# A key-side projection over the contraction in two halves, with loads in the order of the halves

## The chip, the cores and the metric

The program runs on the 8 cores of one Trainium2 chip, cores 0 to 3 on one die and 4 to 7 on the other. There is no traffic between the cores: each one reads its inputs from memory and writes its own part of the outputs. The metric is the device time of the slowest core, in microseconds (us); the median of the runs counts.

## The reference, cut to what matters

The reference is one decoder layer with two groups of heads. Before the heads, the input is conditioned and projected:

```
shift, scale, gate = split(silu(c) @ w_ada + b_ada)
h = x * (1 + scale) + shift
z = h @ w_in                      # contraction over D = 1024
ckv, kr, gk, glr = columns of z   # key-side columns, 432 of them
```

The key-side columns are needed for all 1024 tokens on every core: 256 keys of the gated linear attention, 128 latents, 32 rotary columns, 16 gate columns. The query-side columns are needed only for the core's own 128 tokens. Attention over the keys, the gated linear attention with its state, one decode token of its own for each core, the output projection and a layer norm follow.

## The kernel before, in words

Tokens are in T = 8 blocks of 128; the contraction over D is in KT = 8 slices of 128 rows. The token blocks come in turned, `x_T[:, i]` (512 KB each), so that a slice is the stationary side of a matmul. Float32 accuracy is kept with two parts of each operand: `hT_hi`, `hT_lo` of the tokens and `w_hi`, `w_lo` of the weights, three matmuls for each slice.

The scale isn't put on the tokens but on the weights: `w_hi[k] = w_a[k] * sc[k]` (ScalarE, L1166) and `w_lo[k]` is what remains of it (VectorE, L1525). The shift is a row that is added to z afterwards (`shW`, `columns_out`, L1499).

Each engine runs a program written out by hand in one order, and waits on semaphores. Nothing is reordered by a planner: an instruction behind a waiting one waits too. What the front of the program does:

- SyncE (`load`, L362) issues all large loads on one queue, in this order: constants, the scale's weights `w_scale` in four parts of 1 MB (two slices each, all 1024 columns), token block 0, the key-side weights `w_a` in two halves (864 KB each), blocks 1 and 2, `w_shift` in four parts of 1 MB, block 3, small ones, blocks 4 to 7, `sums`, `mask`. Then it waits for the shift's pass (`shift_rows`) and loads `w_c[0]`, `w_c[1]` and the eight `x_tok` blocks.
- TensorE: `rows_of(0, cs, w_scale, ...)` makes the row silu(c) @ w_scale, with the four groups of 32 columns of the array for slices k % 4; `by_columns` turns the row into columns (the fold, 64 matmul records). The row is copied out of the accumulator between the two (`rows_sc`, half by ScalarE and half by VectorE). Then `z_block(i)` for blocks 0 to 2 with 24 matmuls each, the shift's pass, block 3, the shift's fold, block 4, the decode token's pass over `w_a`, half of block 5, the spreading of the shift's row, the other half of block 5, blocks 6 and 7. `z_block(0)` waits for `w_lo_ready` slice by slice. `z_block(6)` and `z_block(7)` take the accumulators of blocks 0 and 1, and wait for their `columns_out`. Turns (`T1`, L446) and the query-side projections (`own`) follow.
- ScalarE: `turned_hi(b)` makes `hT_hi` of a block, in two buffers, so that block b waits for `z_done` of block b - 2. The eight `w_hi` are made after block 0's.
- VectorE: `turned_lo(b)` (L1481), the scale itself (`sc`, L1489), the eight `w_lo`.

The places that the change touches stand below with their line numbers.

Of the kernel before, what the change touches and what calls it, by code (L numbers as in the profile page):

```python
# [11 lines left out]
ALU = mybir.AluOpType  # L12
# [6 lines left out]
D = 1024  # L19
# [115 lines left out]
def hybrid_step(nc, a, o):  # L135

    with ExitStack() as ctx:
# [96 lines left out]
        w_scale = cut(RA, 0, KT, D)  # L234
# [5 lines left out]
        hT_parts = RH_parts[:].rearrange("p (a s k n) -> p a s k n", a=2, s=2, k=KT)  # L240
        hT_hi, hT_lo = hT_parts[:, 0], hT_parts[:, 1]
        w_a = cut(RW, 0, KT, ZW)
        w_hi, w_lo = (cut(RA_parts, KT * ZW * j, KT, ZW) for j in range(2))
# [108 lines left out]

        def z_bank(i):

            return i % 6
# [4 lines left out]
        def _(sp):  # L360
# [7 lines left out]
            for half in range(2):  # L368
                load(w_a[:, 4 * half:4 * half + 4, :], a["w_a"][:, 4 * half:4 * half + 4, :], f"w_a_in{half}")
            for i in range(1, 3):  # L370
                load(x_T[:, i], a["x_T"][:, i], f"x_in{i}")
            for j in range(4):
                load(w_shift[:, 2 * j:2 * j + 2, :], a["w_shift"][:, 2 * j:2 * j + 2, :], f"shift_in{j}")
            load(x_T[:, 3], a["x_T"][:, 3], "x_in3")
            load(g_kv[:], a["kv_norm_g"].to_broadcast([P, KVR]), "g_kv_in")
            load(rope[:], a["rope"].rearrange("p (t a e) -> p t a e", t=T, a=2), "rope_in")
            for i in range(4, T):
                load(x_T[:, i], a["x_T"][:, i], f"x_in{i}")
            load(sums, a["sums"], "sums_in")
            load(mask_in, a["mask"], "mask_in")  # L380
# [3 lines left out]
            for i in list(range(1, T)) + [0]:  # L384
                sp.wait_ge(S("U_lo"), i + 1)
# [3 lines left out]
            sp.wait_ge(S("z_done"), T)  # L389
# [51 lines left out]
        def _(pe):  # L441
# [6 lines left out]
            def rows_of(bank, stationary, w, n, arrived=None, bias=None):  # L448
# [4 lines left out]
                for k in range(KT):  # L453
                    if arrived:
                        pe.wait_ge(S(arrived(k)), 16)
# [20 lines left out]
            def z_block(i, ks=range(KT)):  # L476

                if i >= 6:
                    pe.wait_ge(S("zA_ready"), i - 5)
                out = banks[:, z_bank(i), 0:ZW]  # L480
                pe.wait_ge(S("U_lo"), i + 1)
                for k in ks:
                    if i == 0:
                        pe.wait_ge(S("w_lo_ready"), k + 1)
                    hi, lo = hT_hi[:, i % 2, k, :], hT_lo[:, i % 2, k, :]
                    mm(out, hi, w_hi[:, k, :], start=(k == 0), stop=False)
                    mm(out, hi, w_lo[:, k, :], start=False, stop=False)
                    last = mm(out, lo, w_hi[:, k, :], start=False, stop=(k == KT - 1))
# [1448 lines left out]
```

## Time and profile before

| | us |
|---|---|
| device time, median of 3 runs | 289.21 |
| the 3 runs | 287.77, 289.21, 304.43 |
| profiled execution, slowest core (core 2), first to last instruction | 284.7 |
| the same span on the other cores | 276.6 to 284.5 |
| TensorE busy on core 2 | 247.7 |
| VectorE / ScalarE / GpSimd busy on core 2 | 102.6 / 96.6 / 50.1 |
| blocks of the key-side projection on core 2 | 26.3 to 75.8 |

The span counts from a core's first instruction to its last one. The profiled execution's own device time isn't shown apart; the median of the runs is 4.5 us over its span, which is what lies around it. A profile's "busy" is the time in which an engine executes; the idle time in brackets ahead of a group carries what ended it. PEclk is the granted clock of TensorE as a share of its upper level: 1.00 is 2.4 GHz, 0.50 is 1.2 GHz, and a number in between is a mix of both over the stretch.

### The profile page before, as it was taken

Reading aid. Unit: us, or ns where it says so; the run is one execution under the profiler, and the core shown is the slowest. Engines: PE = TensorE matmul, PEld = TensorE weight load, DVE = VectorE, ACT = ScalarE, POOL = GpSimd, SP = SyncE. Lnnn points to the kernel's source line nnn. Section 1 sums busy time; section 2 is a strip of 40 time slices with the busy share of each in tenths; the row PEclk is TensorE's granted clock in tenths of the full one; section 3 lists DMA queues with packets and bytes.
Section 4 is the critical chain, followed back from the end, with each engine's and each line's share of the span. In section 5 each row is a group of like instructions: output and inputs, shape, how many; then the busy total and the mean of one; then the engine's idle time right before and its main releaser. Section 6 shows DMA issues by size and latency. Waiting matters only on the chain.

```text
span 284.7 us, 4764 instructions; the slowest of 8 cores (276.6 to 284.7 us)
## 1 busy us (share of the span) xinstructions
PE 247.7 (87%) x1921; PEld 166.2 (58%) x1921; DVE 102.6 (36%) x235; ACT 96.6 (34%) x225; POOL 50.1 (18%) x104
## 2 busy tenths in 40 slices
PE   0664999999989988999999989999629999999990
PEld 0113994969734445568878844745225699983540
DVE  0007403325242221570195352374801343431146
ACT  3007303125346464731440141286704242311010
POOL 2000000003916368603260000025000000000000
PEclk9997799999979999999899999999958999999997
DMA  7999999999979600000034067296970594000002
GB/s 151 314 321 321 353 310 330 352 322 310 294 146 364 241 0 2 0 0 2 1 120 177 2 205 199 41 198 78 186 223 17 168 391 184 0 2 2 0 0 74
DMA packets 9430, 45.59 MB, mean 160 GB/s; under 512 B 1761, under 2 KB 2753, under 8 KB 7106
## 3 DMA queue, kind: packets, MB, share of 16 engines
q1 hardware_dynamic: 8594, 42.58, 49.1%
q0 software_dynamic: 448, 2.62, 4.5%
q8 instruction: 15, 0.25, 0.3%
q10 hardware_dynamic: 368, 0.10, 0.2%
q14 instruction: 5, 0.04, 0.1%
HBM read 43.37 MB, written 0.87 MB: 155 GB/s over the span
## 4 chain that ended last, share of the span: by engine, by line
PE 52%; issue 17%; DMA 17%; SPq 5%; POOL 3%; DVE 2%; ACT 2%; DVEq 0%; POOLq 0%; ACTq 0%
PE banks L443 43%; DMA s_RX<-x_T 10%; DMA s_RG<-cache_kr,s_idx 7%; PE banks L446 6%; SPq L362 5%; PE banks L855 3%; POOL s_RG L1123 2%; ACT s_RG L1166 1%; DVE s_RA L1858 1%; DVE s_RH_parts L1481 0%; POOL s_RG L1142 0%; ACT s_krT L1166 0%; ACT s_RH_parts L1166 0%; ACT s_junk L1166 0%; DVE s_small L1849 0%
## 5 line engine op out<-in xcount | busy, mean ns | idle before, releaser
L443 PE MATMUL banks<-s_RA_parts,s_RH_parts 128*128 128x432 f32 x192 | 41.7, 377 | 3.6 <-DVE s_RA_parts L1525 2.9
L443 PEld LDWEIGHTS banks<-s_RA_parts,s_RH_parts 128*128 128x128 f32 x192 | 37.8, 200 | 7.1 <-issue 3.6
L855 PE MATMUL banks<-s_RB_parts,s_RA_parts 128*128 128x256 f32 x112 | 23.6, 309 | 0.0
L443 PE MATMUL banks<-s_RA,s_cs 128*32 128x512 f32 x32 | 10.2, 785 | 11.6 <-DMA s_RA<-w_scale 11.6
L1166 ACT ACTIVATE s_RG<-banks 128x512 f32<-128x512 f32 (+2 forms) x20 | 9.0, 460 | 32.2 <-PE banks L443 16.7
L855 PEld LDWEIGHTS banks<-s_RB_parts,s_RA_parts 128*128 128x128 f32 x112 | 18.3, 200 | 1.4 <-issue 1.0
L1481 DVE TENSOR_TENSOR s_RH_parts<-s_RX,s_RH_parts 128x1024 fp32r<-128x1024 f32 x8 | 9.8, 1226 | 25.7 <-ACT s_RH_parts L1166 25.6
L1166 ACT ACTIVATE s_RH_parts<-s_RX 128x1024 fp32r<-128x1024 f32 x8 | 8.5, 1057 | 24.9 <-PE banks L443 14.0
L1166 ACT ACTIVATE s_RA<-banks 128x128 f32<-128x128 f32 (+4 forms) x17 | 7.5, 446 | 26.8 <-PE banks L443 26.8
L855 PE MATMUL banks<-s_RB_parts,s_RX_parts 128*128 128x256 f32 x56 | 16.3, 291 | 0.0
L443 PE MATMUL banks<-s_RH,s_ZA 128*128 128x128 f32 x128 | 15.8, 277 | 0.3 <-ACT s_RA L1166 0.3
L443 PEld LDWEIGHTS banks<-s_RH,s_ZA 128*128 128x128 f32 x128 | 14.9, 192 | 0.6 <-issue 0.6
L443 PE MATMUL banks<-s_RB,s_hO 128*128 128x512 f32 x32 | 15.3, 599 | 0.0
L443 PE MATMUL banks<-s_RB,s_qt_mix 128*128 128x512 f32 x32 | 14.7, 602 | 0.0
L443 PE MATMUL banks<-s_RH,s_hO 128*128 128x512 f32 x32 | 14.3, 595 | 0.0
L446 PE MATMUL banks<-s_cst,s_RG 128*128 128x128 f32 x40 | 7.1, 345 | 8.0 <-DMA s_RG<-cache_kr,s_idx 8.0
L443 PEld LDWEIGHTS banks<-s_RA,s_cs 128*32 128x32 f32 x32 | 2.0, 134 | 18.8 <-issue 13.1
L446 PEld LDWEIGHTS banks<-s_cst,s_RG 128*128 128x128 f32 x40 | 6.4, 184 | 8.8 <-issue 8.8
L1035 POOL TENSOR_TENSOR s_rtmp<-s_ZA,s_rope 128x16 f32<-128x16 f32 x8 | 2.1, 258 | 53.2 <-DVE s_ZA L1499 52.7
L855 PEld LDWEIGHTS banks<-s_RB_parts,s_RX_parts 128*128 128x128 f32 x56 | 11.2, 200 | 0.0
L1166 ACT ACTIVATE s_RH<-banks 128x512 f32<-128x512 f32 (+1 forms) x10 | 6.8, 683 | 12.4 <-PE banks L446 9.8
L443 PE MATMUL banks<-s_RB,s_st 128*32 128x512 f32 x64 | 9.2, 709 | 1.1 <-DVE s_ZA L1499 0.8
(264 smaller groups left out, 417.3 us busy)
## 6 DMA issues: line engine op xcount, KB each, us to landing
s_RA<-w_scale SPq DMA_DIRECT2D x4, 1024.0 KB, 12.7
s_RX<-x_T SPq DMA_DIRECT2D x8, 512.0 KB, 23.0
s_RB<-w_shift SPq DMA_DIRECT2D x4, 1024.0 KB, 28.8
s_RB<-w_c SPq DMA_DIRECT2D x2, 2048.0 KB, 18.4
s_RX<-x_tok SPq DMA_DIRECT2D x8, 512.0 KB, 20.7
s_RH<-w_c SPq DMA_DIRECT2D x2, 2048.0 KB, 12.5
s_RB<-w_gatec SPq DMA_DIRECT2D x2, 2048.0 KB, 15.5
s_RB<-w_out SPq DMA_DIRECT2D x2, 2048.0 KB, 12.3
```

Source lines behind the costliest of these rows:

```text
L362: sp.dma_start(dst, src).then_inc(S(name), 16)
L443: return nc.tensor.matmul(out, lhsT, rhs, start=start, stop=stop)
L446: return nc.tensor.transpose(out, v, ident[0:n, 0:n])
L855: last = nc.tensor.matmul(out, v, w, start=(first and n == 0), stop=(i == T - 1 and k % 2 == 1 and n == 2), skip_group_check=True)
L1035: g.tensor_tensor(rtmp[:, 0, 0:hf], kr[:, hf:ROPE], rope[:, i, 1, 0:hf], ALU.mult)
L1123: last = g.tensor_tensor(halves_of(Xl[:, lv, hp, :], s)[:, :, 0, :], halves_of(kq[:, hp, :], s)[:, :, 0, :], halves_of(es[:, hp, lv, :], s ...
L1166: return nc.scalar.activation(out, in_, func, **more)
L1481: v.tensor_tensor(hT_lo[:, b % 2], x_T[:, b], hT_hi[:, b % 2], ALU.subtract).then_inc(S("U_lo"), 1)
L1858: step(v.scalar_tensor_tensor(out=res[:, c], in0=res[:, c], scalar=bag[:, 0:1], in1=g_ln[:, c], op0=ALU.subtract, op1=ALU.mult))
```

## The change

The contraction of the key-side projection is cut in the middle. Half 0 is slices 0 to 3, half 1 is slices 4 to 7. Columns 0 to 511 of `w_scale` give the scale of half 0, columns 512 to 1023 that of half 1, so `w_scale` is loaded, multiplied, copied, folded and put on the weights in two halves as well, each over all eight slices of its own contraction. The unit of work on TensorE is now `z_half(u)` with 12 matmuls; the order is half 0 of blocks 0 to 3, the scale's second half, half 1 of blocks 0 to 3, then both halves of blocks 4 to 7. The buffers of `hT_hi` and `hT_lo` are four of half the size. The shift's pass comes after ten halves (five whole blocks) and no longer after three blocks. Loads of `w_scale` take rows of 2 KB out of rows of 4 KB; blocks 0 to 3 are loaded in halves of 256 KB. Some loads share a semaphore.

```diff
-        w_scale = cut(RA, 0, KT, D)
+        w_scale = [cut(RA, 4096 * half, KT, 512) for half in range(2)]
+        HALF_BLOCKS = [(i, 0) for i in range(4)] + [(i, 1) for i in range(4)] + [(i, half) for i in range(4, T) for half in range(2)]
@@ sync
-            load(cst[:], a["cst"], "cst_in")
+            def load_scale(half):
+                cols = slice(512 * half, 512 * half + 512)
+                for j in range(2):
+                    load(w_scale[half][:, 4 * j:4 * j + 4, :], a["w_scale"][:, 4 * j:4 * j + 4, cols], scale_arrival(half, j))
+                    if half == 0 and j == 0:
+                        load(cst[:], a["cst"], "cst_in")
+            load_scale(0)
+            load_x(0, 0)
+            load_w_a(0)
+            for i in range(1, 4):
+                load_x(i, 0)
+            load_scale(1)
+            load_w_a(1)
+            for i in range(4):
+                load_x(i, 1)
+            load(x_T[:, 4], a["x_T"][:, 4], "x_in4")
             for j in range(4):
-                load(w_scale[:, 2 * j:2 * j + 2, :], a["w_scale"][:, 2 * j:2 * j + 2, :], f"scale_in{j}")
-            load(x_T[:, 0], a["x_T"][:, 0], "x_in0")
...
+                load(w_shift[:, 2 * j:2 * j + 2, :], a["w_shift"][:, 2 * j:2 * j + 2, :], f"shift_in{j // 3}")
+            load(x_T[:, 5], a["x_T"][:, 5], "x_in5")
...
@@ tensor
-            def z_block(i, ks=range(KT)):
-                if i >= 6:
+            def z_half(u, ks=range(4)):
+                i, half = HALF_BLOCKS[u]
+                if i >= 6 and half == 0:
                     pe.wait_ge(S("zA_ready"), i - 5)
                 out = banks[:, z_bank(i), 0:ZW]
-                pe.wait_ge(S("U_lo"), i + 1)
-                for k in ks:
+                pe.wait_ge(S("U_lo"), u + 1)
+                for k4 in ks:
+                    k = 4 * half + k4
                     if i == 0:
                         pe.wait_ge(S("w_lo_ready"), k + 1)
...
-            rows_of(0, cs, w_scale, D, lambda k: f"scale_in{k // 2}").then_inc(S("scale_rows"), 1)
...
+            def scale_half(half):
+                if half == 1:
+                    pe.wait_ge(S("scale_in1"), 32)
+                rows_of(6 + half, cs, w_scale[half], 512, None if half else lambda k: scale_arrival(0, k // 4)).then_inc(S("scale_rows"), 1)
+                pe.wait_ge(S("cst_in"), 16)
+                pe.wait_ge(S("rows_sc"), half + 1)
+                by_columns(..., rows_sc[:, cols], 4, fold).then_inc(S("scale_folded"), 1)
+            scale_half(0)
+            for u in range(4):
+                z_half(u)
+            scale_half(1)
+            for u in range(4, 10):
+                z_half(u)
+            rows_of(6, cs, w_shift, D, ...).then_inc(S("shift_rows"), 1)
+            z_half(10)
             pe.wait_ge(S("rows_sh"), 2)
             by_columns(...).then_inc(S("shift_folded"), 1)
-            z_block(4)
+            z_half(11, range(2))
             pe.wait_ge(S("st_ready"), 2)
             rows_of(6, st, w_a, ZW, lambda k: f"w_a_in{k // 4}").then_inc(S("pass_done"), 1)
-            z_block(5, range(4))
+            z_half(11, range(2, 4))
             pe.wait_ge(S("zsb_a"), 1)
             mm(banks[:, 7, 0:ZW], pick0, zsb_a).then_inc(S("shift_spread"), 1)
...
-            z_block(5, range(4, KT))
-            z_block(6)
+            z_half(12)
+            z_half(13)
...
-            z_block(7)
+            z_half(14)
+            z_half(15)
@@ scalar
+            scale_copied(0)
             turned_hi(0)
+            weights_hi(0)
+            for u in range(1, 4):
+                turned_hi(u)
+            scale_copied(1)
+            weights_hi(1)
+            for u in range(4, 12):
+                turned_hi(u)
@@ vector
             turned_lo(0)
+            scale_out(0)
+            weights_lo(0)
+            for u in range(1, 4):
+                turned_lo(u)
+            scale_out(1)
+            weights_lo(1)
+            for u in range(4, 12):
+                turned_lo(u)
```

`weights_hi(half)` and `weights_lo(half)` are the four `w_hi` and the four `w_lo` of a half; `scale_copied` is the copy of a 512-wide row, now by ScalarE alone; `scale_out` is the scale's addition for four slices.

## Rows read from the trace of the kernel before

**Rows 1.** The page, part 1: busy time, share of the span, instructions.
```profile
PE 247.7 (87%) x1921; PEld 166.2 (58%) x1921; DVE 102.6 (36%) x235; ACT 96.6 (34%) x225; POOL 50.1 (18%) x104
```
**Rows 2.** Span and granted clock of core 6.
```profile
core 6: 279.2 us, clock 0.974
```
**Rows 3.** The chain of work that ended last, core 2: start, us, what.
```profile
16.32 28.80 DMA s_RX<-x_T
...
47.51 28.40 PE banks L443 x228
...
193.01 18.94 DMA s_RG<-cache_kr,s_idx
```
**Rows 4.** Timeline of TensorE, core 2: start, us, instructions, idle before them.
```profile
19.86 1.92 PE L443 MATMUL banks<-s_RA,s_cs 128*32 128x512 f32 x8 [1.50 <-DMA s_RA<-w_scale]
22.67 0.70 PE L443 MATMUL banks<-s_cst,s_ZA 128*32 128x2 f32 x64 [0.90 <-DVE s_ZA L1485]
26.26 16.93 PE L443 MATMUL banks<-s_RA_parts,s_RH_parts 128*128 128x432 f32 x72 [2.88 <-DVE s_RA_parts L1525]
43.13 3.68 PE L443 MATMUL banks<-s_RB,s_cs 128*32 128x512 f32 x32
...
62.80 0.46 PE L443 MATMUL banks<-s_cst,s_ZA 128*32 128x1 f32 x28
...
70.94 4.96 PE L443 MATMUL banks<-s_RA_parts,s_RH_parts 128*128 128x432 f32 x24
75.75 0.81 PE L446 MATMUL banks<-s_cst,s_ZA 128*128 128x128 f32 x6
```
**Rows 5.** The same timeline on core 3, its first three blocks.
```profile
25.67 15.71 PE L443 MATMUL banks<-s_RA_parts,s_RH_parts 128*128 128x432 f32 x72 [2.88 <-DVE s_RA_parts L1525]
```
**Rows 6.** The same timeline on core 6, its block 3.
```profile
48.45 6.53 PE L443 MATMUL banks<-s_RA_parts,s_RH_parts 128*128 128x432 f32 x24 [3.16 <-DVE s_RH_parts L1481]
```
**Rows 7.** Stretches of core 2: busy time by engine, PEclk, DMA share, GB/s.
```profile
25.00:32.00 7.00, 5.74 (x16) 5.32 (x17) 5.95 (x9) 5.20 (x9) 0.00 (x0) 0.51 0.98 332
...
76.00:80.00 4.00, 2.51 (x18) 1.31 (x19) 1.24 (x3) 3.48 (x16) 3.39 (x10) 0.97 0.86 237
80.00:83.00 3.00, 3.00 (x16) 0.45 (x8) 0.90 (x3) 0.30 (x2) 0.00 (x0) 0.50 0.62 111
...
85.00:90.00 5.00, 5.00 (x15) 2.09 (x14) 1.59 (x5) 3.70 (x13) 3.27 (x8) 1.00 1.06 349
```
**Rows 8.** Timeline of SyncE's queue, core 2: two groups of load issues.
```profile
1.19 1.86 SPq L362 DMA_DIRECT2D s_RA<-w_scale  x4
...
3.91 1.52 SPq L362 DMA_DIRECT2D s_RW<-w_a  x2
```
**Rows 9.** DMA issues, us to landing: scale parts 2 and 4, then both w_a halves.
```profile
s_RA<-w_scale SPq DMA_DIRECT2D x1, 1024.0 KB, 11.0
s_RA<-w_scale SPq DMA_DIRECT2D x1, 1024.0 KB, 17.2
s_RW<-w_a SPq DMA_DIRECT2D x1, 864.0 KB, 20.4
s_RW<-w_a SPq DMA_DIRECT2D x1, 864.0 KB, 22.1
```
**Rows 10.** Timeline of ScalarE, core 2.
```profile
24.76 4.49 ACT L1166 ACTIVATE s_RA_parts<-s_RW,s_sc 128x432 fp32r<-128x432 f32 x8 [1.38 <-DVE s_sc L1489]
...
62.91 0.53 ACT L1166 ACTIVATE s_RG<-banks 128x432 f32<-128x432 f32 x1 [2.69 <-PE banks L443]
...
117.22 1.05 ACT L1166 ACTIVATE s_RA_parts<-s_RX 128x1024 fp32r<-128x1024 f32 x1
```
**Rows 11.** Timeline of VectorE, core 2.
```profile
23.41 1.23 DVE L1481 TENSOR_TENSOR s_RH_parts<-s_RX,s_RH_parts 128x1024 fp32r<-128x1024 f32 x1 [0.88 <-ACT s_RH_parts L1166]
25.45 4.72 DVE L1525 SCALAR_TENSOR_TENSOR s_RA_parts<-s_RW,s_sc,s_RA_parts 128x432 fp32r<-128x432 f32 x8 [0.72 <-ACT s_RA_parts L1166]
63.47 0.61 DVE L1499 TENSOR_TENSOR s_ZA<-banks,s_RG 128x432 f32<-128x432 f32 x1 [3.03 <-ACT s_RG L1166]
```

More of the change, by code:

```diff
@@ new lines, in load_w_a, with load_x @@
+            def load_w_a(half):
+                load(w_a[:, 4 * half:4 * half + 4, :], a["w_a"][:, 4 * half:4 * half + 4, :], f"w_a_in{half}")
+            def load_x(i, half):
+                load(x_T[:, i, 4 * half:4 * half + 4], a["x_T"][:, i, 4 * half:4 * half + 4], x_arrival(i, half))
+            load_scale(0)
[7 more added lines that the diff above has]
+                load_x(i, 1)
@@ L378, in _ @@
+            for i in range(6, T):
                 load(x_T[:, i], a["x_T"][:, i], f"x_in{i}")
             load(sums, a["sums"], "sums_in")
-            load(mask_in, a["mask"], "mask_in")
+            load(mask_in, a["mask"], "sums_in")
             sp.wait_ge(S("shift_rows"), 1)
@@ L384, in _ @@
             for i in list(range(1, T)) + [0]:
-                sp.wait_ge(S("U_lo"), i + 1)
+                sp.wait_ge(S("U_lo"), halves_done(i))
                 if i == 0:
@@ L1078, in _ @@
             rotary_key(3)
-            pool.wait_ge(S("x_in0"), 16)
+            for half in range(2):
+                pool.wait_ge(S(x_arrival(0, half)), 16)
             pool.wait_ge(S("st_ready"), 2)
@@ L1203, in _ @@
             f(shW, banks[:, 7, 0:ZW], ACT.Copy).then_inc(S("shW_ready"), 1)
-            turned_hi(7)
+            turned_hi(14)
+            turned_hi(15)
             act.wait_ge(S("set"), 10)
@@ L1476, in _, with turned_lo, scale_out, weights_lo @@
                 v.memset(glT[j], 1.0).then_inc(S("set"), 1)
[L1477 to L1485 removed]
+            def turned_lo(u):
+                i, half = HALF_BLOCKS[u]
+                dve.wait_ge(S("U_hi"), u + 1)
+                dve.wait_ge(S(x_arrival(i, half)), 16)
+                v.tensor_tensor(hT_lo[:, u % 4], x_T[:, i, 4 * half:4 * half + 4], hT_hi[:, u % 4], ALU.subtract).then_inc(S("U_lo"), 1)
+            def scale_out(half):
+                dve.wait_ge(S("scale_folded"), half + 1)
+                dve.wait_ge(S("pack_in"), 16)
+                ks = slice(4 * half, 4 * half + 4)
+                v.scalar_tensor_tensor(out=sc[:, ks], in0=banks[:, 5, 8 * half:8 * half + 8].rearrange("p (k c) -> p k c", k=4), scalar=1.0,
+                                       in1=by_slice(1)[:, ks], op0=ALU.add, op1=ALU.add).then_inc(S("sc_ready"), 1)
+            def weights_lo(half):
+                dve.wait_ge(S(f"w_a_in{half}"), 16)
+                dve.wait_ge(S("sc_ready"), half + 1)
+                for k in range(4 * half, 4 * half + 4):
+                    dve.wait_ge(S("w_hi_ready"), k + 1)
+                    v.scalar_tensor_tensor(out=w_lo[k], in0=w_a[:, k, :], scalar=sc[:, k, 0:1], in1=w_hi[k], op0=ALU.mult,
+                                           op1=ALU.subtract).then_inc(S("w_lo_ready"), 1)
             turned_lo(0)
[L1487 to L1490 removed]
+            scale_out(0)
             def columns_out(i):
@@ L1518, in gate_parts @@
                 v.scalar_tensor_tensor(out=zneg[i % 2], in0=zmin[i % 2], scalar=2.0, in1=z, op0=ALU.mult, op1=ALU.subtract).then_inc(S("zn_ready"), 1)
-            for k in range(KT):
-                dve.wait_ge(S("w_hi_ready"), k + 1)
-                dve.wait_ge(S("w_a_in1" if k >= 4 else "w_a_in0"), 16)
-                dve.wait_ge(S("sc_ready"), 1)
-                v.scalar_tensor_tensor(out=w_lo[:, k, :], in0=w_a[:, k, :], scalar=sc[:, k, 0:1], in1=w_hi[:, k, :], op0=ALU.mult,
-                                       op1=ALU.subtract).then_inc(S("w_lo_ready"), 1)
-            for b in range(1, 4):
-                turned_lo(b)
+            weights_lo(0)
[5 more added lines that the diff above has]
+                turned_lo(u)
             dve.wait_ge(S("shift_rows"), 1)
             v.tensor_copy(rows_sh[:, 512:D], banks[:, 7, :]).then_inc(S("rows_sh"), 1)
-            turned_lo(4)
-            turned_lo(5)
             dve.wait_ge(S("shift_folded"), 1)
```

109 lines of the change are left out of this document (49 added, 60 removed).

## The prediction

> **What bounds the kernel now.** I read the shares of busy time first: TensorE is busy 247.7 of 284.7 us, two and a half times as long as the next engine [rows 1]. Then the chain of waits: from 47.51 it runs for 28.40 us through TensorE alone, and behind it stands one transfer, a token block issued at 16.32 that landed 28.80 us later, at 45.12 [rows 3]. So the front has two parts. Until 26 us the core waits for loads; from 26.26 until the turns begin at 75.75, TensorE works almost without a break [rows 4]. What begins at 75.75 depends on TensorE having finished the blocks, and every later stage hangs on that, so I ask one question only: does this moment, which I call the end of the blocks, move?
>
> TensorE's timeline shows three things ahead of 26.26: the last quarter of the scale's pass waits for its load and begins at 19.86, the fold runs 22.67 to 23.37, and 2.88 us pass until the first remainder of the weights is there [rows 4]. The view of stretches adds the clock: over 25 to 32 us the granted clock was 0.51, the lower level of 1.2 GHz, after the idle stretch; over 85 to 90 it was 1.00, or 2.4 GHz [rows 7]. The first three blocks (72 matmuls) took 16.87 us from 26.26 to 43.13, where 24 matmuls at the upper level take 4.96 [rows 4], thus 14.9 for 72. The lower clock cost core 2 2.0 us there, and core 3 0.8 us (15.71) [rows 5].
>
> **The change, part by part.**
>
> *When the first half can start.* Landing times give a curve of what the one queue delivers. The scale's four parts are issued from 1.19 on, 0.46 apart [rows 8], and its second and fourth part land 11.0 and 17.2 us after issue [rows 9]: 2.3 MB of the queue is there at 12.65, 4.3 MB at 19.8. The halves of w_a, issued at 3.91 and 4.69, land at 24.3 (5.7 MB) and 26.8 (6.6 MB) [rows 8, 9]. In the new order half 0 of the scale ends at 2.3 MB as well, 12.65. Ahead of the first half of w_a there are then only 3.4 MB: by the curve 16.6. That, not the scale, is the last thing to arrive: pass, copy and fold of half 0 are done by about 15.5 (the pass's last quarter 1.0, copy gap 0.90, half the fold 0.35 [rows 4]). From w_hi's first start to TensorE's first matmul it was 1.5 us (24.76 to 26.26) [rows 4, 10]. The start moves from 26.26 to about 18.3: **8.0 us earlier**.
>
> *The first four halves.* They are two blocks' worth, 9.8 us, plus the clock. The array has had even less to do before 18.3 than before 26.26, so I take core 2's 2.0 us again: they end at 30.1. The scale's second half ends at 6.2 MB, by the curve 25.8, and w_a's second half at 7.1 MB, about 28.3. Neither is waited for: TensorE gets there last.
>
> *The second scale half stands bare on the path.* TensorE has nothing between `scale_half(1)` and half 4. The pass is 16 records, half of the shift's 32 in 3.68 us: 1.84, no extra, since the same work stood in front of the blocks before. Behind it come the gap of 0.90 for the copy and half a fold, 0.35. Then the weights. Here the order counts: `z_half(4)` waits for `U_lo` before its first matmul, and ScalarE makes all four w_hi before `turned_hi(4)`. So what TensorE waits for after the fold is the scale's addition with its handovers (0.4), four w_hi (half of 4.49, 2.25), turned_hi of 512 columns (half of the 1.05 of 1024, with its start 0.6) [rows 10], turned_lo of 512 (half of 1.23, 0.65) [rows 11], and handovers of 0.3: **4.2 us** idle. VectorE's four w_lo lie beside this (half of 4.72). Sum: 30.1 + 1.84 + 0.90 + 0.35 + 4.2 = 37.4.
>
> *The clock a second time.* Nothing in the trace shows this stall. Bounds: no cost, if the clock stays up, as it did at 0.97 over the broken stretch 76 to 80; or a stretch at 0.50, as there from 80 to 83 [rows 7]. After 2.88 us of idleness it fell, and 4.2 us is more: I take another 2.0 us. The Trainium skill (TensorE: Matmul & The Clock Gate, "HAM oscillation") has the rule that a kernel whose waits recur between short bursts of work pays the cold clock once for each wait. By that rule the second 2.0 stands in the sum; if only the first is paid, as before, the end is 2.0 earlier.
>
> *The rest of the blocks.* From 26.26 to 75.75 are 49.5 us. Without core 2's clock loss (2.0), its wait for block 3 (0.7, from 46.81 to 47.51 [rows 3, 4]) and the two blocks already done (9.8) there remain 37.0. One new wait comes in: half 12 takes block 0's accumulator and needs `columns_out(0)`. Before, half of block 5 lay between the spreading and block 6; now half 12 follows at once. After the spreading come copy (0.53) and addition (0.61) with handovers, 62.91 to 64.08 [rows 10, 11], while TensorE has only 0.4 of small matmuls [rows 4]: 0.8 us. End of the blocks: 37.4 + 2.0 + 37.0 + 0.8 = **77.2 against 75.75, 1.5 us later**. Checked the other way: 8.0 gained, 0.7 for block 3; lost 5.45 of bare stall, 2.2 of pass and fold, 2.0 of clock, 0.8: 1.75 us, the same within rounding.
>
> *What costs nothing.* The shift's pass is moved from 43.13 to about 54, and `w_shift` now ends at 12.7 MB of the queue; it ended at 11.7 MB by 43.1, so it is there by about 47. The `w_c` and `x_tok` loads behind `shift_rows` are held up by 11 us. They are 8.2 MB, at 332 GB/s [rows 7] 25 us from 57.8: all landed by 84. TensorE's first use of w_c is after the turns at 75.75 and w_c goes first in the queue; ScalarE's first use of x_tok is at 117.22 [rows 10]. If these covers were gone, each us of lateness would be a us of the total. Three more issues on SyncE are hidden behind a full queue. For the 2 KB rows of the scale there is no price in the trace; nothing at all below (512 KB transfers alone, 85 to 90, ran at 349 GB/s, the large ones at 332 [rows 7]), a tenth as the upper end: 0.2 MB ahead of the start, 0.7 us. I take 0 and keep 0.7 for the range.
>
> Later stages wait for TensorE's work and shift with it. The span becomes 284.7 + 1.5 = 286.2; the median of the runs is 4.5 over the span, so the time is **290.7 us**.
>
> **The rivals.**
>
> *Earlier and warm.* Both cold stretches stay away, and w_a lands 1 us sooner. The end of the blocks is at 77.2 - 4.0 - 1.0 = 72.2, the time 285.7. For it: core 3 lost only 0.8 us to the clock [rows 5]. On cores that wait longer for blocks the gain is larger: core 6 waited 3.16 us for block 3 and then paid 6.53 for it instead of 4.96 [rows 6], 4.7 us that go away as the blocks come earlier. Were such a core the slowest, warm halves would give about 283. Against it: core 6 ends at 279.2 [rows 2], the slowest cores aren't the ones that waited, and TensorE starts half 0 after a longer quiet stretch than ever before. Chance 0.23, of which 0.10 beyond 2%.
>
> *Slower: the small pieces are slow.* The place is the queue ahead of half 0 and of the second scale half. If pieces of 2 KB moved at half the rate, the 2.3 MB ahead of the start would cost 7 us more and the scale's second half would land at about 42, behind the end of the four halves: 302. From a rate of about two thirds of that of large pieces on, the loss passes 2%. Against it are the 349 GB/s of 4 KB pieces. The Trainium skill (DMA: Bandwidth & Descriptors, "Bandwidth") says to batch transfers to 1 MiB or more; the queue of many transfers in the trace doesn't show that need at 512 KB. Chance 0.12.
>
> *No effect.* The start isn't moved, since w_a is held back by something else and the order of loads is as good as before; the bare stall isn't there either because the order of ScalarE lets it hide. 289.2; chance 0.05.
>
> **How the numbers follow.** The forecast, with its own range of 287 to 294, has 0.60. About 2% (5.8 us) is what a measurement of this kernel can tell from no change. The low end of the range, 286, is the sum with both clock terms gone (286.7) and the load 0.7 sooner; the high end, 295, is the sum with both cold stretches half as long again (2.0), the small pieces (0.7) and a slowest core with 1.5 us more. Faster by over 2%: 0.10; slower by over 2%: 0.13 (the small pieces, and clocks at their worst); within: 0.77.
>
> **What would show it.** The first matmul of half 0 near 18.3, released by VectorE's remainder, with a granted clock near 0.5 for several us. The scale's second pass right behind half 3, without a wait for its load, near 30. Then 0.9, a fold of 32 records, and about 4.2 us of idleness ended by `turned_lo` (L1481's new line) and not by w_lo; then low clock again. A wait of some 0.8 us ahead of half 12. The end of the blocks at about 77. I am wrong if the pass near 30 waits for `w_scale` (small pieces), if the idleness is under 3 us (the order on ScalarE doesn't matter), or if later waits swallow or add to the 1.5 us: the gather from 193.01 on [rows 3] would then begin at another distance from the end of the blocks.

## The result, and the profile after

The changed kernel took 293.02 us as the median of 4 runs (290.43 to 293.94), the kernel before 288.49 beside it (4 runs, 287.73 to 304.43). The ratio is 1.0225 [1.0121, 1.0329]: slower, by about 2%. Timed again beside other runs of both kernels (e0), it was 291.58 against 286.41, 1.0312 [1.0198, 1.0427]. In some executions the cores of one die run at a lower clock than those of the other; a ratio with its interval leaves such runs and runs far above the fastest out, so it isn't the quotient of the medians beside it, and where a profiled execution shows it (e1 to e4) I compare durations on cores 0 to 3 alone. The forecast was 290.7 and slightly slower; the range of 286 to 295 held the time, but the loss is about three times the 1.5 us that the sum gave (4.5 us between the medians, 4.0 at the end of the blocks).

The profiled execution took 293.94 us; its slowest core, core 5, has a span of 292.1. From the page of the changed kernel, the rows that answer to [rows 1, 9]:

```profile
PE 248.7 (85%) x1921; PEld 167.2 (57%) x1921; DVE 106.5 (36%) x243; ACT 97.8 (33%) x234; POOL 50.5 (17%) x104
DMA packets 11543, 45.60 MB, mean 156 GB/s; under 512 B 1825, under 2 KB 2817, under 8 KB 9730
HBM read 43.37 MB, written 0.87 MB: 151 GB/s over the span
s_RA<-w_scale SPq DMA_DIRECT2D x4, 1024.0 KB, 16.4
```

TensorE's work is the same, and so is what is read from memory. What differs is the number of packets (9,430 before), and the landing time of the scale's loads: 16.4 us median, 12.7 before.

Where did the time go? I read the moment at which the turns begin, the end of the blocks, on all eight cores:

| mean of 8 cores, us | before | changed | forecast |
|---|---|---|---|
| TensorE's first matmul of a block | 25.96 | 20.8 (19.07 to 23.28) | 18.3 |
| from there to the end of the blocks | 49.6 | 58.8 | 58.9 |
| end of the blocks | 75.6 | 79.6 (77.64 to 82.16) | 77.2 |
| from there to the end of the span | 204.9 | 204.8 | shifts with it |

So on the mean the whole loss of 4.0 us is in the front, and what follows only moves. The slowest core, which sets the time, lost more: its blocks end at 81.59 (core 5), where those of the slowest core before ended at 75.75, 5.8 us of the 7.4 between the two spans. The work from the first matmul to the end of the blocks came out as forecast. The start did not. TensorE's timeline of core 2 in the changed kernel, one of the four cores that start early (it answers to [rows 4]; columns as there):

```profile
9.55 1.93 PE L473 MATMUL banks<-s_RA,s_cs 128*32 128x512 f32 x8 [9.55 <-DMA s_RA<-w_scale]
13.49 1.94 PE L473 MATMUL banks<-s_RA,s_cs 128*32 128x512 f32 x8 [2.02 <-DMA s_RA<-w_scale]
16.24 0.61 PE L473 MATMUL banks<-s_cst,s_ZA 128*32 128x2 f32 x32 [0.81 <-ACT s_ZA L1212]
19.07 11.56 PE L473 MATMUL banks<-s_RA_parts,s_RH_parts 128*128 128x432 f32 x48 [2.22 <-DVE s_RA_parts L1553]
30.55 1.93 PE L473 MATMUL banks<-s_RA,s_cs 128*32 128x512 f32 x16
33.29 0.43 PE L473 MATMUL banks<-s_cst,s_ZA 128*32 128x2 f32 x32 [0.81 <-ACT s_ZA L1212]
37.84 17.04 PE L473 MATMUL banks<-s_RA_parts,s_RH_parts 128*128 128x432 f32 x72 [4.12 <-DVE s_RH_parts L1539]
54.81 3.68 PE L473 MATMUL banks<-s_RB,s_cs 128*32 128x512 f32 x32
66.65 0.46 PE L473 MATMUL banks<-s_cst,s_ZA 128*32 128x1 f32 x28
67.98 4.97 PE L473 MATMUL banks<-s_RA_parts,s_RH_parts 128*128 128x432 f32 x24 [0.87 <-DVE s_ZA L1566]
73.41 4.96 PE L473 MATMUL banks<-s_RA_parts,s_RH_parts 128*128 128x432 f32 x24
78.22 0.49 PE L476 MATMUL banks<-s_cst,s_ZA 128*128 128x128 f32 x3
79.17 0.88 PE L476 MATMUL banks<-s_cst,s_ZA 128*128 128x128 f32 x6 [0.47 <-DVE s_ZA L1566]
```

Almost every step of the forecast can be read off. The second pass stands at 30.55 behind the 48 matmuls of the first four halves, with no wait for its load. Then come 0.81 for the copy, the fold, and 4.12 us of idleness that `turned_lo` (L1539) ends, and not w_lo (L1553). Ahead of half 12 stands the new wait of 0.87. One small wait I had not forecast: 0.47 after the first turn, on VectorE's work for `columns_out`.

The same view of core 5, the slowest:

```profile
11.15 1.94 PE L473 MATMUL banks<-s_RA,s_cs 128*32 128x512 f32 x8 [11.15 <-DMA s_RA<-w_scale]
16.50 1.93 PE L473 MATMUL banks<-s_RA,s_cs 128*32 128x512 f32 x8 [3.42 <-DMA s_RA<-w_scale]
22.22 11.71 PE L473 MATMUL banks<-s_RA_parts,s_RH_parts 128*128 128x432 f32 x48 [2.37 <-DVE s_RA_parts L1553]
41.15 17.13 PE L473 MATMUL banks<-s_RA_parts,s_RH_parts 128*128 128x432 f32 x72 [4.12 <-DVE s_RH_parts L1539]
```

Here the scale's second load is there only at 16.50, 3 us later than on core 2, and everything behind it is later by the same. Cores 0, 3, 5 and 7 look like this (second load at 15.35 to 17.71, end of the blocks 80.1 to 82.2), cores 1, 2, 4 and 6 like core 2 (13.49 to 13.73, and 77.6 to 78.2). Three of the four late ones have the three longest spans. Of each pair of neighbouring cores (0 and 1, 2 and 3, 4 and 5, 6 and 7) exactly one is late. The chain of waits of core 5 up to 24 us shows what was last there (start, duration, what):

```profile
1.80 1.60 SPq L377
3.45 1.42 SPq L377
4.91 15.61 DMA s_RW<-w_a
20.60 0.67 ACT s_RA_parts L1212
21.40 0.68 DVE s_RA_parts L1553
22.22 2.14 PE banks L473 x5
```

and that of core 2:

```profile
1.80 11.65 DMA s_RA<-w_scale
13.49 1.98 PE banks L473 x8
```

On core 2 the scale is last (w_a landed at 17.3, just ahead of the first w_hi), on core 5 w_a, which stands behind the scale in the same queue. SyncE's issues are slower on core 5 too (1.60 and 1.42 us, on core 2 0.85 and 0.99; before they came 0.46 apart [rows 8]). But the scale's second load was issued at 1.80 on both cores, so its 3 us are not the issue's. What the queue delivered on core 5 in the view of stretches (bounds, length, busy time of the five engines, granted clock, DMA share, GB/s):

```profile
0.00:5.00 5.00, 0.00 (x0) 0.00 (x0) 0.31 (x2) 1.28 (x1) 1.59 (x13) 1.00 0.40 46
5.00:10.00 5.00, 0.00 (x0) 0.00 (x0) 0.00 (x0) 1.50 (x2) 0.00 (x0) 1.00 0.90 239
10.00:15.00 5.00, 1.94 (x8) 0.23 (x8) 0.00 (x0) 0.00 (x0) 0.27 (x1) 1.00 1.03 287
```

and on core 4, its neighbour, in the last of these stretches:

```profile
10.00:15.00 5.00, 2.05 (x12) 0.20 (x8) 0.00 (x0) 0.00 (x0) 0.27 (x1) 1.00 1.02 344
```

In the kernel before, core 2 had 113, 280 and 308 GB/s in the same stretches. From 5 us on the DMA engines of core 5 are nearly as busy (0.90 and 1.03, there 0.98 and 0.98), and move less. The pairs show where the rest goes: from 10 to 15 us the late core of each pair gets 285 to 300 GB/s and its neighbour 339 to 352, 624 to 646 together. Before, the two cores of a pair got 302 to 321 each, 609 to 631 together. So at that time the pair as a whole is no slower; its two cores share unevenly.

The clock, from the same view of core 2:

```profile
34.00:38.00 4.00, 0.16 (x1) 0.16 (x1) 3.23 (x6) 4.00 (x8) 0.00 (x0) 0.87 1.02 346
38.00:42.00 4.00, 4.00 (x12) 3.67 (x13) 1.59 (x3) 0.36 (x1) 0.00 (x0) 0.50 1.01 342
42.00:46.00 4.00, 4.00 (x18) 3.77 (x17) 0.69 (x1) 1.02 (x2) 0.00 (x0) 0.77 0.98 321
```

After the idleness TensorE runs at 0.50, the lower level, until about 44: 12 matmuls in 4 us, as in [rows 7] after the first wait. It costs 2.0 us on the mean of the cores by the forecast's measure (72 matmuls in 16.8 against three times a block's 4.95, 14.8, at the upper level), and 2.5 against the 14.33 that 72 matmuls in a row take there (e7 below). The first stretch costs 1.65 (48 matmuls in 11.5 against 9.85). So the clock is paid twice, as forecast, and the rule of the Trainium skill that the forecast took for it (TensorE: Matmul & The Clock Gate, "HAM oscillation") agrees with this trace: two waits (2.22 and 4.12 us on core 2), each with a stretch at the lower level behind it.

### The profile page after: what moved, and what is told of

Read it like the earlier page. It is cut to its first block, busy times and chain, and to the rows that moved or that the text cites. A ratio compares the mean times of both kernels' runs of the same rounds, so it can differ in the third digit from the quotient of the medians.

```text
span 292.1 us, 4797 instructions; the slowest of 8 cores (277.2 to 292.1 us)
## 1 busy us (share of the span) xinstructions
PE 248.7 (85%) x1921; PEld 167.2 (57%) x1921; DVE 106.5 (36%) x243; ACT 97.8 (33%) x234; POOL 50.5 (17%) x104
## 4 chain that ended last, share of the span: by engine, by line
PE 59%; issue 17%; DMA 11%; DVE 5%; POOL 3%; ACT 3%; SPq 1%; DVEq 0%; POOLq 0%; ACTq 0%
PE banks L473 50%; DMA s_RG<-cache_kr,s_idx 6%; PE banks L476 6%; DMA s_RW<-w_a 5%; PE banks L900 2%; POOL s_RG L1169 2%; SPq L377 1%; DVE s_RA_parts L1553 1%; DVE s_small L1624 1%; ACT s_RG L1212 1%; DVE s_ZA L1566 1%; DVE s_ZA L1574 1%; DVE s_RA L1924 0%; ACT s_RA_parts L1212 0%; POOL s_RG L1188 0%
## 5 line engine op out<-in xcount | busy, mean ns | idle before, releaser
L473 PE MATMUL banks<-s_RA_parts,s_RH_parts 128*128 128x432 f32 x192 | 44.2, 392 | 7.4 <-DVE s_RH_parts L1539 4.1
L473 PEld LDWEIGHTS banks<-s_RA_parts,s_RH_parts 128*128 128x128 f32 x192 | 39.8, 210 | 11.1 <-DVE s_RH_parts L1539 4.2
L1539 DVE TENSOR_TENSOR s_RH_parts<-s_RX,s_RH_parts 128x512 fp32r<-128x512 f32 x16 | 10.4, 688 | 31.1 <-ACT s_RH_parts L1212 31.1
L473 PE MATMUL banks<-s_RA,s_cs 128*32 128x512 f32 x32 | 5.8, 828 | 14.6 <-DMA s_RA<-w_scale 14.6
L473 PEld LDWEIGHTS banks<-s_RH,s_ZA 128*128 128x128 f32 x128 | 14.9, 192 | 0.6 <-issue 0.6
L1212 ACT ACTIVATE s_RH_parts<-s_RX 128x512 fp32r<-128x512 f32 x16 | 9.2, 621 | 13.3 <-PE banks L473 6.7
L1212 ACT ACTIVATE s_ZA<-banks 128x512 f32<-128x512 f32 (+1 forms) x4 | 2.3, 582 | 29.2 <-PE banks L473 29.2
L473 PEld LDWEIGHTS banks<-s_RA,s_cs 128*32 128x32 f32 x32 | 0.8, 125 | 17.2 <-issue 12.0
## 6 DMA issues: line engine op xcount, KB each, us to landing
s_RA<-w_scale SPq DMA_DIRECT2D x4, 1024.0 KB, 16.4
s_RH<-w_c SPq DMA_DIRECT2D x2, 2048.0 KB, 16.3
```

The source lines that it names most:

```text
L473: return nc.tensor.matmul(out, lhsT, rhs, start=start, stop=stop)
L1212: return nc.scalar.activation(out, in_, func, **more)
L1539: v.tensor_tensor(hT_lo[:, u % 4], x_T[:, i, 4 * half:4 * half + 4], hT_hi[:, u % 4], ALU.subtract).then_inc(S("U_lo"), 1)
```

## The experiments

All start from the changed kernel unless told otherwise. Theory A says that the loss beyond the forecast comes from loading the scale in rows of 2 KB out of rows of 4 KB; the rival, that it comes from what follows the start (bare stall, clock, new waits). There are three sets of runs, each with its own runs of the kernel before: e1 to e4 (median before 289.8), e5 to e8 (286.17), and e0 with e9 to e11 (286.41). The changed kernel itself was run in the last of them and ahead of all three. Where no interval stands, there is only the quotient of the medians, and a difference of 1% in it is well inside the spread of the runs.

**e0. The change once more**, for the pattern of late cores.

> The changed kernel itself, once more, on the chip and beside the runs of the three others of this job. All theories: 1.5 to 2.5% above the kernel before, with the start of half 0 near 19 us on some cores and near 22 on others.

291.58 us against 286.41, 1.0312 [1.0198, 1.0427]. The first block starts at 21.26, 18.96, 21.91, 18.95, 19.41, 21.65, 18.93 and 23.13 on cores 0 to 7: again four late cores, but now 0, 2, 5 and 7. So lateness belongs to no certain core, but again one core of each pair is late. The same holds in each of the seven profiled executions of a halved kernel with the scale in rows of 2 KB (the changed kernel, e0, e3, e4, e5, e6, e10): of each pair one core starts at 20.6 to 23.3 and the other at 18.4 to 19.5. In the four with rows of 8 KB (e1, e7, e8, e11) all cores start at 17.6 to 19.6. End of the blocks 79.2 on the mean.

**e1. Rows of 8 KB.** The scale's weights are stored half by half, with nothing else changed.

```diff
-                    load(w_scale[half][:, 4 * j:4 * j + 4, :], a["w_scale"][:, 4 * j:4 * j + 4, cols], scale_arrival(half, j))
+                    load(w_scale[half][:, 4 * j:4 * j + 4, :], a["w_scale"][:, half, 4 * j:4 * j + 4], scale_arrival(half, j))
```

> The changed kernel, with the scale's weights stored in memory half by half, so that each of the four 1 MB loads takes rows of 8 KB where it took rows of 2 KB. Theory A (the rows of 2 KB are why the scale's second load landed late): the last quarter of the first scale pass starts near 12.7 us on all cores (13.5 to 17.7 in the changed kernel), the first matmul of half 0 near 18.5 (mean 20.8), the end of the blocks about 2 us earlier, total near 291. Rival B (the order and size of the first transfers, or the cores' sharing of memory, is why): pass and first matmul stay at 16 and 21 on most cores, total near 293.

292.41 us (6 runs) against 289.8, 1.009 by the medians. No core is late any more: the second load is there at 12.1 to 13.7 everywhere, and the first block starts at 18.1 to 19.4, mean 18.8 against 20.8. But of these 2 us little arrives at the end of the blocks: 78.3 to 80.4 on die 0. TensorE's timeline of core 2:

```profile
19.22 12.37 PE L472 MATMUL banks<-s_RA_parts,s_RH_parts 128*128 128x432 f32 x48 [2.21 <-DVE s_RA_parts L1552]
39.19 17.85 PE L472 MATMUL banks<-s_RA_parts,s_RH_parts 128*128 128x432 f32 x72 [4.12 <-DVE s_RH_parts L1538]
```

The same idle time of 4.12, but 12.37 and 17.85 where the changed kernel has 11.56 and 17.04. Over die 0, the time from the first matmul to the end of the blocks was 60.5 us against 58.8 on the same four cores. Part of the earlier start was given back as time at the lower clock. Whether the rows have to do with that is open: the second pass, too, took 2.15 to 2.31 us on all cores here (1.92 in the changed kernel), and 2.19 to 2.31 in e2, from the same set of runs, with other rows. The rows set the start; of a gain at the end of the blocks e1 alone shows 0.3 us on die 0 (79.1 against 79.4). The tokens' halves of blocks 0 to 3 are still loaded in rows of 2 KB out of 4 KB here, 256 KB at a time, and no core is late, so rows of that size are not enough by themselves; the late cores come with the scale's 1 MB loads.

**e2. Rows of 1 KB**, out of a pitch of 2 KB (the stored weights are padded; the same bytes are moved).

> The changed kernel, with the scale's weights padded in memory so that its loads take pieces of 1 KB, twice as many. Theory A (small pieces cost): the first scale pass and the first matmul of half 0 come another 2 us or more later than in the changed kernel, total 295 or more. Rival B (not the pieces): no difference to the changed kernel, 293.

296.12 us (4 runs) against 289.8, 1.022 by the medians. The first block started at 19.5 to 20.6, mean 20.1, 1.3 later than with rows of 8 KB, and on no core as late as 21. So the small pieces cost about 1.3 us, evenly. The late cores are something else: they come with 2 KB out of 4 KB, and not with 1 KB out of 2 KB, which has twice as many pieces. Theory A's mark, a start 2 us later than in the changed kernel, didn't show (20.1 against 20.8); the total is as high as it said, and what adds to it behind the start isn't shown.

**e3. The token blocks of half 4 ahead of the second weights.**

```diff
+            turned_hi(4)
+            turned_hi(5)
...
-            for u in range(4, 12):
+            for u in range(6, 12):
```

The same stands on VectorE with `turned_lo`.

> The changed kernel, with the tokens' parts of halves 4 and 5 made ahead of the second scale half on ScalarE and VectorE (their buffers are free by then). Theory A (the 4.1 us ahead of half 4 are set by the order on these two engines, since the tokens' part stands behind four weights): the idle time falls to about 1.9 us, the blocks end 2.2 us earlier, total near 291. Rival (the weights themselves set it): it stays above 3.5 us and TensorE then waits for the four remainders; total near 293.

290.6 us (4 runs) against 289.8, 1.003 by the medians. On core 2:

```profile
35.56 14.48 PE L473 MATMUL banks<-s_RA_parts,s_RH_parts 128*128 128x432 f32 x72 [1.87 <-DVE s_RA_parts L1555]
```

The idle time falls from 4.12 to 1.87 on all cores and is now ended by w_lo: of the 4.1 us, 2.25 were order alone. Three cores (2, 3, 5) kept the clock up (14.4 to 14.9 for 72 matmuls), five did not (16.3 to 16.7). Over die 0 the time from the first matmul to the end of the blocks fell by 2.4 us, to 56.4.

**e4. The array kept busy**: extra matmuls, whose results nobody reads, in the three waits (2, 2 and 4 of them).

```diff
+            def more_work(moving, n):
+                for _ in range(n):
+                    mm(banks[:, 7, :], ident, moving)
+
+            def quiet_of_load():
+                pe.wait_ge(S("cst_in"), 16)
+                more_work(w_scale[0][:, 0, :], 2)
...
+                pe.wait_ge(S(x_arrival(0, 0)), 16)
+                more_work(x_T[:, 0, 0:4].rearrange("p k n -> p (k n)"), 4 if half else 2)
```

> The changed kernel plus extra matmuls whose results nobody reads, in the three idle stretches of TensorE at the front: two (512 columns) while it waits for the scale's second load, two ahead of half 0, four ahead of half 4. Theory A (both groups of halves pay the lower clock): the first 48 matmuls fall from 11.5 to about 10.0 us, the 72 behind half 4 from 16.9 to about 15.0, the blocks end up to 3.4 us earlier, total near 290. Rival (the clock isn't lost to these idle stretches, or the extra matmuls take as long as they save): durations stay at 11.5 and 16.9, or the start comes later by the extra work, total 293 or more.

291.57 us (5 runs) against 289.8, 1.006 by the medians. Core 1:

```profile
16.30 1.98 PE L473 MATMUL banks<-s_RX,s_cst 128*128 128x512 f32 x4
18.77 9.63 PE L473 MATMUL banks<-s_RA_parts,s_RH_parts 128*128 128x432 f32 x48 [0.48 <-DVE s_RA_parts L1566]
31.42 3.70 PE L473 MATMUL banks<-s_RX,s_cst 128*128 128x512 f32 x8
35.61 14.36 PE L473 MATMUL banks<-s_RA_parts,s_RH_parts 128*128 128x432 f32 x72 [0.49 <-DVE s_RH_parts L1552]
```

9.63 and 14.36 are the upper level: with the waits filled, the same matmuls take 1.8 and 2.6 us less than on core 1 of the changed kernel (11.38 and 16.95). On cores 0 and 5, where 2.40 and 2.18 us of waiting ahead of half 0 stayed unfilled, the 48 matmuls still took 11.2. That shows the clock terms for what they are. The blocks end 2.8 us earlier on die 0 (76.6 against 79.4). The late loads remain, and the latest core starts at 23.20.

**e5. The spreading before the last slices of half 11**, against the 0.87.

```diff
-            z_half(11, range(2))
+            z_half(11, range(1))
...
-            z_half(11, range(2, 4))
+            z_half(11, range(1, 2))
...
+            z_half(11, range(2, 4))
```

> The changed kernel, with block 5's second half cut so that its last two slices come behind the spreading of the shift's row, as a cover for block 0's columns. Theory A (the 0.87 us ahead of half 12 are the missing cover): the wait goes away, the blocks end 0.9 us earlier, total about 292. Rival (half 12 waits for something else): it stays, 293.

292.63 us, 1.02 [1.011, 1.029]. The wait is gone. Half 12 follows half 11 in one row of 30 matmuls (core 1):

```profile
65.40 6.15 PE L473 MATMUL banks<-s_RA_parts,s_RH_parts 128*128 128x432 f32 x30
```

From the first matmul to the end of the blocks it is 58.05 us instead of 58.8, 0.8 less. The term was sized right. In the total it can't be told apart.

**e6. The second pass inside the first halves**: it is put between slices of half 3, so that three slices of block matmuls stand beside copy and fold; the tokens of half 4 come first here too.

```diff
+                if half == 1:
+                    z_half(3, range(1, 2))
...
-            for u in range(4):
+            for u in range(3):
...
+            z_half(3, range(1))
...
+            z_half(3, range(2, 4))
```

> The changed kernel with the tokens' parts of halves 4 and 5 made first, and with the scale's second pass and its fold put between the slices of half 3 (one slice, pass, one slice, fold, two slices). Theory A (copy, fold and weights stand bare on the path only because no matmuls are left beside them): of the 0.81 and 1.87 us of idleness that remain with the tokens first at most 0.8 in all stay, the 72 matmuls behind fall from 16.7 towards 15 us because TensorE idles less; the blocks end about 3.5 us earlier than in the tokens-first kernel, total near 287. Rival (the scale's second half hasn't landed by then): the pass waits for its load by 1 us or more, total near 290.

289.78 us (11 runs), 1.0096 [1.0034, 1.0158]. The end of the blocks is at 72.2 to 78.8, spread as widely as the starts (18.5 to 22.3). Over die 0, from the first matmul to the end of the blocks, it is 55.5 us, 3.3 less, though a new wait stands ahead of the fold: on core 1 it is 1.92 instead of 0.81, and the chain shows what is behind it. ScalarE's copy now stands behind `turned_hi(4)`, and this waits for its token block:

```profile
19.97 15.38 DMA s_RX<-x_T
```

Still slower than before.

**e7. All repairs together**: rows of 8 KB, tokens first, the pass between, the spreading first.

> All four repairs in one kernel: rows of 8 KB, tokens of halves 4 and 5 first, the second pass between the slices of half 3, slices of block 5 behind the spreading. Theory A (the change lost by its bare stalls, not by the halves themselves): the blocks end near 73 (75.6 before, 79.6 changed), total near 286, at or below the kernel before. Rival (the halves cost in themselves, for instance through the clock or through transfers that come late): total 289 or more, with a wait that none of the four took away.

280.49 us (4 runs, 279.6 to 283.52) against 286.17: 0.9857 [0.9749, 0.9965], faster than before by 1.4%. Core 2:

```profile
19.63 10.60 PE L472 MATMUL banks<-s_RA_parts,s_RH_parts 128*128 128x432 f32 x39 [2.22 <-DVE s_RA_parts L1559]
30.16 1.92 PE L472 MATMUL banks<-s_RA,s_cs 128*32 128x512 f32 x16
32.01 0.86 PE L472 MATMUL banks<-s_RA_parts,s_RH_parts 128*128 128x432 f32 x3
33.25 1.45 PE L472 MATMUL banks<-s_RA_parts,s_RH_parts 128*128 128x432 f32 x6
35.20 14.33 PE L472 MATMUL banks<-s_RA_parts,s_RH_parts 128*128 128x432 f32 x72 [0.49 <-DVE s_RA_parts L1559]
72.06 1.14 PE L475 MATMUL banks<-s_cst,s_ZA 128*128 128x128 f32 x6
```

Instead of 4.12 us in one piece, 0.49 is left (and 0.7 to 1.3 ahead of the fold on five other cores), and behind it the clock is up (14.33). The end of the blocks is at 70.3 to 72.1 on all cores, mean 71.1 against 79.6.

**e11. The same kernel again.**

> The kernel with the four repairs again, beside the others of this job. Theory A: about 1.5 to 2% faster than the kernel before, 3.5% faster than the changed one. Rival (its first result was luck of the chip): within 1% of the kernel before.

282.97 us as the median of 4 runs (280.45 to 312.71) beside 286.41, with the end of the blocks at 69.8 to 71.8. For the front this confirms e7. For the total it confirms only half: the runs that a ratio would count are 280.45 and 284.56, beside 281.57, 281.95 and 283.95 of the kernel before, a mean of 282.5 each. So Theory A's second part holds (3.0% under the 291.4 of the same mean in e0, and in e7's set of runs 3.8% under e5, 281.2 against 292.3), while a gain over the kernel before shows in one of the two sets alone.

**e8. All repairs and the extra matmuls.**

> The kernel with the four repairs plus extra matmuls whose results nobody reads, two while TensorE waits for the scale's second load and two ahead of half 0. Theory A (what is left is the lower clock of the first halves, some 1.7 us): the first halves run at the upper level from the start, the blocks end 1 to 2 us earlier than with the four repairs alone, total near 284.5. Rival (the extra work delays half 0 by as much): no difference to the four repairs.

283.27 us, 0.9862 [0.9757, 0.9967]. The 39 matmuls of the first halves now run at the upper level (7.83 to 7.88 us on seven cores, 9.72 on core 1), and it brings nothing. They end earlier, and then TensorE waits ahead of the fold, 2.42 us on core 2, for the same reason as in e6:

```profile
9.95 20.80 DMA s_RX<-x_T
```

The token block of half 4 lands at 30.75, and ScalarE's copy comes after it. The end of the blocks is at 72.2 on the mean, against 71.1 in e7. Here the loads set the pace, and a higher clock in front of them was worth nothing.

**e10. The repairs without the rows**: e7 with the scale loaded in 2 KB rows again.

> The kernel with the four repairs without one of them: the scale's weights are in memory as in the changed kernel, and its loads take rows of 2 KB. Theory A (the rows of 2 KB cost as much as the order of the work): total near 287 to 289, 2 to 3% above the kernel with all four, with half 0 starting near 22 on the slow cores. Rival (the rows cost little, the order does it): within 1% of the kernel with all four.

287.7 us (5 runs), 1.0197 [1.0121, 1.0273]. Starts at 18.68 to 23.10, end of the blocks at 71.6 to 76.8, mean 75.0 against 71.1. Of these 3.9 us the start makes 1.6. The rest comes with a wait ahead of the fold, 0.97 to 2.70 us on all eight cores (0 to 1.25 in e7), since the token block of half 4 is late here as in e6; core 1:

```profile
34.02 0.43 PE L473 MATMUL banks<-s_cst,s_ZA 128*32 128x2 f32 x32 [2.10 <-ACT s_ZA L1217]
```

In company the rows are worth 3.9 us at the end of the blocks, and 1.9% of the time (a mean of 287.8 against the 282.5 of e11). Theory A holds.

**e9. The kernel before, with nothing but the rows**: its four scale loads are cut as four slices by 512 columns, still 1 MB each, in rows of 2 KB out of 4 KB.

```diff
-            for j in range(4):
-                load(w_scale[:, 2 * j:2 * j + 2, :], a["w_scale"][:, 2 * j:2 * j + 2, :], f"scale_in{j}")
+            for j in range(2):
+                for half in range(2):
+                    ks, cols = slice(4 * j, 4 * j + 4), slice(512 * half, 512 * half + 512)
+                    load(w_scale[:, ks, cols], a["w_scale"][:, ks, cols], f"scale_in{2 * j + half}")
```

> The kernel before with nothing changed but the four loads of w_scale, which take four slices by 512 columns (rows of 2 KB out of rows of 4 KB) where they took two slices by 1024 columns (8 KB). Its first pass waits for two loads at a time. Theory A (rows of 2 KB out of rows of 4 KB land late by themselves, on some of the cores by 3 us): all 4 MB have landed 1 to 4 us later than before on several cores, the first block starts at 28 to 30 on those (26 before), total 0.5 to 1.5% above the kernel before. Rival (late only together with the changed order of the queue): the first block starts no later than 27.5 on any core (the wait for two loads at once costs some 1 us), total within 0.5%.

292.33 us (5 runs), 1.0308 [1.0162, 1.0453]. Core 0:

```profile
15.11 3.98 PE L445 MATMUL banks<-s_RA,s_cs 128*32 128x512 f32 x16 [15.11 <-DMA s_RA<-w_scale]
24.31 3.97 PE L445 MATMUL banks<-s_RA,s_cs 128*32 128x512 f32 x16 [5.23 <-DMA s_RA<-w_scale]
32.74 16.05 PE L445 MATMUL banks<-s_RA_parts,s_RH_parts 128*128 128x432 f32 x72 [2.55 <-DVE s_RA_parts L1527]
80.54 0.82 PE L448 MATMUL banks<-s_cst,s_ZA 128*128 128x128 f32 x6
```

The last pair of loads is there at 24.31. On four other cores it is there between 22.0 and 24.6, on three at 19.8 to 20.6 (19.86 for the last quarter in [rows 4]). The first block starts at 27.5 to 32.8, mean 30.7 against 25.96; the end of the blocks is at 79.0 against 75.6. The coarser wait of the pass (for pairs of loads) is in these numbers: from the start of the last part of the pass to the first block it is 8.2 us on the mean, 6.6 before. So of the 4.7 us at the start 1.6 are the coarser wait, and 3.1 are loads that land later. Again the pairs share unevenly, from 10 to 15 us 209 to 221 GB/s for one core of each and 306 to 351 for the other, where the kernel before had 302 to 321. With none of the halving, no second stall and no second cold clock, this kernel loses as much as the whole change. Theory A's landing times hold, up to 5 us late instead of 4; of the total's 3.1% a part belongs to the coarser wait.

## Why the prediction was right or wrong

- **The end of the blocks as the one thing that counts: right.** From there to the end of the span it is 204.9 us before and 204.8 after, on the mean of the cores; on the slowest core 208.95 and 210.51.
- **The start at 18.3: wrong.** It is 19.1 to 19.3 on four cores, 21.0 to 23.3 on the others, 20.8 on the mean. The step that failed is the term for the 2 KB rows, taken as 0 with 0.7 at most. Its bound was misread, too: the last 512 KB block of `x_tok` in 4 KB rows, issued at 76.6, landed at 81.7, and what moved at 349 GB/s from 85 to 90 [rows 7] were other loads, `w_c` of 2 MB and `w_uq` of 768 KB among them. From 65 to 75, with the `x_tok` blocks under way, it was 312 and 321 GB/s, and neither says anything of 2 KB out of a 4 KB row. Measured: about 2 us on the mean (20.8 against 18.8 in e1), up to 4.5 on the late cores; and the slowest core sets the time. The rival of the small pieces had the right place and was put at 0.12. Its own mark didn't show: the second pass never waited for its load, since TensorE got there late.
- **w_a as the last to arrive: half right.** It is so on three of the late cores (0, 3 and 5; 20.5 on core 5), while on core 7 it was the scale (17.67). On core 2 both came out together: w_a landed at 17.3 where the curve gave 16.6, the scale at 13.45 where it gave 12.65, and the pass behind the scale's last load was 1.94 and not 1.0, since half 0 has two loads and not four. The start followed 0.8 later than forecast. Core 2 is the core that the sum was made for, and its blocks end at 78.22, 1.0 later than forecast; the rest of the miss is the late cores.
- **The bare second stall: right.** 4.12 us against 4.2, the gap 0.81 against 0.90, the fold 0.43 against 0.35, ended by `turned_lo`. e3 and e7 show its parts: 2.25 us are order, nearly all the rest can be covered. (The forecast's check the other way counts the half fold's 0.35 twice; without that it gives 1.4 us and not 1.75, still the same within rounding.)
- **The clock a second time: right.** 2.0 us on the mean, as summed (2.5 against e7's row); the first stretch 1.65 against 2.0. e4 shows both by taking them away.
- **Half 12: right**, 0.87 against 0.8, and worth 0.8 when taken out (e5). The 0.47 after the first turn was not foreseen.
- **The moved shift pass and the later w_c and x_tok: right**, as far as the sum of the later stages shows, which took as long as before; the shift's pass begins at 54.81 without a wait.
- **Size and chance.** The sum gave +1.5, the front lost 4.0, and the medians differ by 4.5. Of the 2.5 us missed at the end of the blocks, the start accounts for all, 2.0 of it by the rows (e1). That the time fell inside the range owes something to its width: the late cores weren't in it. One argument against the fast rival doesn't stand either: core 7 waited for blocks 3 and 4 (2.54 and 1.19 us) and was, with 284.3, nearly as slow as core 2.

Open: why the scale's loads in 2 KB out of 4 KB rows make one core of each pair late, which one changing from run to run, while 1 KB out of 2 KB makes none. The uneven sharing is seen in the traces, its mechanism isn't; no kernel was run with one core of a pair alone. Open too, whether the longer time at the lower clock in e1 comes from the earlier start or from that execution, and whether the repaired kernel is faster than the one before (e7) or equal to it (e11).

## What to carry to other kernels

A load in front of everything must be priced by its own rows. Before cutting a tensor by columns, store it so that each part stays solid, and look at all cores, since the slowest one sets the time. When a stage is split to start its first half earlier, the second half's preparation needs cover of its own: put the producers in the order in which the consumer will miss them, and some of the consumer's work between pass and fold. Together these took 3 to 4% off the changed kernel: from a loss of 2 to 3% to a gain of 1.4% in one set of runs and to no difference in another. Leaving the rows out gave more than half of it back (5.3 of 8.9 us between the means of e0, e10 and e11); the other repairs weren't left out one by one.

## What the hardware showed

- The same 1 MB loads, with the same bytes, land 1.5 to 5 us later in rows of 2 KB out of 4 KB on half of the eight cores: one of each neighbouring pair, not the same one each time, in seven executions of seven. Meanwhile its neighbour gets more (in the changed kernel 339 to 352 GB/s against 285 to 300). Alone in the kernel before (e9) five cores had them 2.7 us late or more, and that kernel lost 3.1% [1.6%, 4.5%], 1.6 of the 4.7 us at its start by the coarser wait.
- Rows of 1 KB out of 2 KB cost 1.3 us against rows of 8 KB, without late cores (e2 and e1).
- The record of the granted clock can be blind at its beginning. On core 2 of the changed kernel it says 1.00 from 19 us on,

```profile
19.00:24.00 5.00, 4.93 (x15) 4.62 (x16) 3.46 (x6) 2.30 (x5) 0.00 (x0) 1.00 0.96 292
24.00:30.00 6.00, 6.00 (x32) 5.76 (x32) 0.00 (x0) 0.00 (x0) 0.00 (x0) 1.00 0.99 312
```

yet in the first of these stretches 15 matmuls take 4.93 us, as many in the time as the 12 of 38 to 42, for which the record says 0.50. Durations show the level where the record doesn't.
- An idle time of 1.87 us was followed by the lower level on five cores and by the upper on three (e3); which of the two comes is not to be told from the length of the wait alone. On four of the five (0, 1, 6 and 7) the second pass ahead of the wait had already taken 2.1 to 2.3 us instead of 1.92, so there the clock fell before the wait. The same idle stretch of 4.12 us was followed by the lower level on all eight cores of the changed kernel, and one of 0.49 by none of e7's.
